# Prefix blocks in reverse order with one state sum in PSUM, repaced row loads, and an early first convolution column

## What was changed

The prefix blocks are taken from last to first. The decay of a block to the end of the prefix is then known when its keys are made: `nbP` is carried from block to block, and the keys are scaled to the end of the whole prefix. All 16 transposed key tiles and all 16 normed row tiles stay in SBUF (`pre_ktm`, whose eviction moves from ScalarE to VectorE), and one `pre_state` sums the 16 tiles in PSUM for each head, evicted once to bfloat16; `G32`, its read-modify-write per block and the cast in `pre_final_a` are gone. Pieces of `pre_state` are put into the last two rounds, beside `gate_a` and beside the first `gate_h`.

The transposed prefix blocks lie in the columns of `hT` that later hold main rows. The row ring has 8 buffers instead of 4; the rows of one block use six free weight slots. A block's loads are issued two rounds ahead, each block's behind the last load of the block before, the first behind the twelfth conditioning weight instead of the finished shift. One of the four eviction pairs in `norm_b` moves, in every second block, from ScalarE to VectorE. The constants of `setup_late` load after the rounds, but `wa` and `walpha` still early. The first convolution column's weights are requested ahead of the value weights, and its first five of ten pieces run before `pre_final_b`; the query weights wait for a row group.

```diff
         xnP, r_xnP = ring("xnP", B0, 2048, 16, "pre")
-        for o_, n_ in ((C0, 3), (C0 + 30720, 1)):
+        for o_, n_ in ((C0, 3), (C0 + 30720, 2), (D0 + 16384, 2), (D0 + 37888, 4)):
             xa, xb = ring("xnQ%d" % o_, o_, 2048, n_, "pre")
             xnP, r_xnP = xnP + xa, r_xnP + xb
-        NXN = 20
         hTp, r_hTp = [], []
-        for i in range(3):
-            o_ = D0 + 21504 + i * 8192
-            hTp.append(view(o_, 8192).rearrange("p (k t) -> p k t", k=KT))
-            r_hTp.append([mreg("hTp%d_%d" % (i, k), [(o_ + k * 1024, o_ + (k + 1) * 1024)], "pre") for k in range(KT)])
+        for c_ in (1536, 512, 1024):
+            hTp.append(hT[:, :, c_:c_ + 512])
+            r_hTp.append([mreg("hTp%d_%d" % (c_, k), [(A0 + (k * TX + c_) * 2, A0 + (k * TX + c_ + 512) * 2)], "pre") for k in range(KT)])
         S32 = view(D0 + 34816, 4096, F32).rearrange("p (h v) -> p h v", h=NH)
...
         r_Sbf = [mreg("Sbf_%d" % h, [(D0 + 38912 + h * 512, D0 + 38912 + (h + 1) * 512)], "gla") for h in range(NH)]
-        G32, r_G32 = ring("G32", C0 + 6144, 4096, NH, "pre", F32)
         kdP, r_kdP = [], []
...
             r_bcP.append([mreg("bcP%d_%d" % (i, h), [(o_ + h * 2048, o_ + (h + 1) * 2048)], "pre") for h in range(NH)])
-        kdtmP, r_kdtmP = ring("kdtmP", D0 + 16384, 1024, 5, "pre")
+        kdtmP, r_kdtmP = ring("kdtmP", C0 + 6144, 1024, 16, "pre")
         GT = view(C0 + 6144, 8192).rearrange("p (k d) -> p k d", k=KT)
...
         xin, r_xin = ring("xin", U0, 4096, 4, "xin", F32)
+        xin2, r_xin2 = ring("xinB", D0 + 21504, 4096, 4, "xin", F32)
+        xin, r_xin = xin + xin2, r_xin + r_xin2
+        for s_ in (9, 11, 0):
+            xin.append(wring[:, s_:s_ + 2, :].rearrange("p a b -> p (a b)").bitcast(F32))
+            r_xin.append(Reg("xinW%d" % s_))
+            overlap(r_xin[-1], wregs[s_])
+            overlap(r_xin[-1], wregs[s_ + 1])
         xnb_, r_xnb = ring("xnb", U0, 2048, 2, "late")
...
-        def wfm(part, i):
+        def wfm(part, i, after=()):
             s = wslot()
-            dma("pool", wring[:, s, :], wfm_d[FM_OFF[part] + i], reads=[], writes=[wregs[s]])
+            dma("pool", wring[:, s, :], wfm_d[FM_OFF[part] + i], reads=after, writes=[wregs[s]])
             return W(s)
...
             dma("sp", gn[:], gn_d[:, :], [], [r_gn])
-            dma("pool", wa[:], wa_d.rearrange("p (k c) -> p k c", c=16), [], [r_wa])
-            dma("pool", walpha[:], w_alpha[:, :], [], [r_walpha])
...
+        mdregs = []
...
                     ts(modT[:, mi, kk, :], psf(b)[:, 0:3], vecs[:, col:col + 1], None, ALU.add, None, [r_ps[b], r_vecs], [r_modT[mi]])
+                    mdregs.append(u.reg)
                     yield
...
             for j, (src, R) in enumerate(tiles):
-                xi = rot("xin", 4)
-                xo = rot("xnP", NXN)
+                xi = 8 + j if i == NPB + NG - 2 else rot("xin", 8)
+                xlast[0] = xi
+                xo = rot("xnP", 16) if i < NPB else 16 + rot("xnM", 11)
                 dma("sp", xin[xi][0:R, :], src, after, [r_xin[xi]])
...
                         rr = [r_ps[b], r_modT[1], r_modT[0]]
-                        if kp % 2 == 0:
+                        if kp == 0 or (kp == 2 and i % 2):
                             act(o_, i_, AF.Identity, rr, [dregs[k]], scale=modT[:, 1, k, seq:seq + 1], bias=modT[:, 0, k, seq:seq + 1])
...
             if i < NPB:
-                return [(xp[(i * 4 + j) * 128:(i * 4 + j + 1) * 128, :], 128) for j in range(4)]
+                return [(xp[((NPB - 1 - i) * 4 + j) * 128:((NPB - 1 - i) * 4 + j + 1) * 128, :], 128) for j in range(4)]
             return [(xm[t * 128:(t + 1) * 128, :], 128) if t < NPT else (xs[:, :], 64) for t in GTILES[i - NPB]]
...
                 yield
-            ts(nbP[:, st, :], bcP[st][:, :, 511], -1.0 / 16, None, ALU.mult, None, r_bcP[st], [r_nbP[st]])
-            act(deP[:, st, :], nbP[:, st, :], AF.Exp, [r_nbP[st]], [r_deP[st]])
+            if pb == 0:
+                ts(nbP[:, st, :], bcP[st][:, :, 511], -1.0 / 16, None, ALU.mult, None, r_bcP[st], [r_nbP[st]])
+            else:
+                stt(nbP[:, st, :], bcP[st][:, :, 511], -1.0 / 16, nbP[:, 1 - st, :], ALU.mult, ALU.add, r_bcP[st] + [r_nbP[1 - st]], [r_nbP[st]])
             yield
...
-        def pre_state(pb):
+        def pre_ktm(pb):
             st = pb % 2
-            kts = []
             for t in range(4):
-                ki = rot("kdtmP", 5)
-                kts.append(ki)
+                ki = pb * 4 + t
                 b = newbank()
                     tr(psb(b)[:, h * 128:(h + 1) * 128], kdP[st][:, h, t * 128:(t + 1) * 128], identb[:, :], [r_kdP[st][h], r_identb], [r_ps[b]])
-                act(kdtmP[ki], psb(b)[:, 0:512], AF.Copy, [r_ps[b]], [r_kdtmP[ki]])
-                if t % 2 == 1:
-                    yield
-            bk = newbank()
-            for h in range(NH):
-                for t in range(4):
-                    mm(psf(bk)[:, h:h + 1], kdtmP[kts[t]][:, h * 128:(h + 1) * 128], onesb[:, :], t == 0, t == 3, [r_kdtmP[kts[t]], r_onesb], [r_ps[bk]])
-            if pb == 0:
-                cp(ksum[:], psf(bk)[:, 0:4], [r_ps[bk]], [r_ksum])
-            else:
-                tt(ksum[:], ksum[:], deP[:, st, :], ALU.mult, [r_ksum, r_deP[st]], [r_ksum])
-                tt(ksum[:], psf(bk)[:, 0:4], ksum[:], ALU.add, [r_ps[bk], r_ksum], [r_ksum])
+                cp(kdtmP[ki], psb(b)[:, 0:512], [r_ps[b]], [r_kdtmP[ki]])
+                yield
+        def pre_state():
+            NT = NPB * 4
+            xs_ = [xts[j // 4][j % 4][0] for j in range(NT)]
             for h in range(NH):
                 for hf in range(2):
-                    for t in range(4):
-                        xo = xts[pb][t][0]
-                        mm(psf(b + hf), kdtmP[kts[t]][:, h * 128:(h + 1) * 128], xnP[xo][:, hf * 512:(hf + 1) * 512], t == 0, t == 3,
-                           [r_kdtmP[kts[t]], r_xnP[xo]], [r_ps[b + hf]])
-                if pb == 0:
-                    cp(G32[h], psf2(b), [r_ps[b], r_ps[b + 1]], [r_G32[h]])
-                else:
-                    stt(G32[h], G32[h], deP[:, st, h:h + 1], psf2(b), ALU.mult, ALU.add, [r_G32[h], r_deP[st], r_ps[b], r_ps[b + 1]], [r_G32[h]])
-                yield
+                    for j in range(NT):
+                        mm(psf(b + hf), kdtmP[j][:, h * 128:(h + 1) * 128], xnP[xs_[j]][:, hf * 512:(hf + 1) * 512], j == 0, j == NT - 1,
+                           [r_kdtmP[j], r_xnP[xs_[j]]], [r_ps[b + hf]])
+                        if j % 8 == 7:
+                            yield
+                    (act(Gbf[h][:, hf * 512:(hf + 1) * 512], psf(b + hf), AF.Copy, [r_ps[b + hf]], [r_Gbf[h]]) if hf else
+                     cp(Gbf[h][:, hf * 512:(hf + 1) * 512], psf(b + hf), [r_ps[b + hf]], [r_Gbf[h]]))
+            b = newbank()
+            for h in range(NH):
+                for j in range(NT):
+                    mm(psf(b)[:, h:h + 1], kdtmP[j][:, h * 128:(h + 1) * 128], onesb[:, :], j == 0, j == NT - 1, [r_kdtmP[j], r_onesb], [r_ps[b]])
+            cp(ksum[:], psf(b)[:, 0:4], [r_ps[b]], [r_ksum])
+            yield
         def pre_final_a():
-            for h in range(NH):
-                act(Gbf[h], G32[h], AF.Copy, [r_G32[h]], [r_Gbf[h]])
             for h in range(NH):
...
         run(norm_a(0))
-        setup_late()
+        dma("pool", wa[:], wa_d.rearrange("p (k c) -> p k c", c=16), [], [r_wa])
+        dma("pool", walpha[:], w_alpha[:, :], [], [r_walpha])
         run(mod_fm_gen([(0, 0, 0), (1, 1, 1)]))
...
             wk.append(u)
-        na1 = norm_a(1, [r_modT[0]])
-        next(na1)
+        NBK = NPB + NG
+        nas = [None] * NBK
+        def begin(i):
+            if i < NBK and nas[i] is None:
+                nas[i] = norm_a(i, ldafter[0])
+                next(nas[i])
+                ldafter[0] = [r_xin[xlast[0]]]
+        ldafter = [[mdregs[11]]]
+        begin(1)
+        begin(2)
         run(norm_t(0))
-        spread([(na1, 8), (pre_gate(0), 6)])
-        NBK = NPB + NG
-        for s_ in range(-1, NBK - 1):
+        cp(hT[:, :, TM:TX], hTp[0][:, :, 510:512], r_hTp[0], [r_hTh])
+        spread([(pre_gate(0), 6), (nas[1], 7)])
+        state = pre_state()
+        spread([(norm_t(1), 4), (pre_keys(0, wk), 4), (nas[2], 7)])
+        for s_ in range(0, NBK - 2):
             parts = []
+            begin(s_ + 3)
+            begin(s_ + 4)
+            parts.append((norm_t(s_ + 2), 4))
             if s_ + 3 < NBK:
-                parts.append((norm_a(s_ + 3), 8))
-            if s_ + 2 < NBK:
-                parts.append((norm_t(s_ + 2), 4))
-            if 0 <= s_ < NPB:
+                parts.append((nas[s_ + 3], 7))
+            if 0 < s_ < NPB:
                 parts.append((pre_keys(s_, wk), 4))
-            if 0 < s_ + 1 < NPB:
+            if s_ + 1 < NPB:
                 parts.append((pre_gate(s_ + 1), 6))
             if 0 <= s_ - 1 < NPB:
```

(27 more changed lines are left out.)

## What the kernel has to compute

```python
mod = (c @ w_mod + b_mod)[:, None, :]
sh1, sc1, g1, sh2, sc2, g2 = jnp.split(mod, N_MOD, axis=-1)
h = rmsnorm(x, norm1_g) * (1 + sc1) + sh1
z = h @ w_in
q, k, v, g, a, cb, cc, ch, ga, gb = split(z)
la = log_sigmoid(a @ w_alpha + b_alpha) / 16             # per head and key channel
S = exp(sum(la))*S + einsum('bjhd,bjhv->bhdv', k*exp(decay to the end), v)   # carried state
o = q S (causal, decayed); o = rmsnorm(o) * gla_norm_g * silu(g)
y_a = o @ w_gla_out
y_b = (cb * causal_conv(cc * ch)) @ w_conv_out
m = (sigmoid(ga) * y_a + sigmoid(gb) * y_b) @ w_o
x = x + g1 * m        # then RMSNorm, SwiGLU of width 2816, residual, final RMSNorm
```

## Where the time went without the edit

| | us |
|---|---|
| time, median of 3 runs | 1478.5 |
| profiled execution, its own time | 1476.27 |
| span of its slowest core (4) | 1474.7 |
| spans of the eight cores | 1464.9 to 1474.7 |
| TensorE matmul busy | 1332.5 (90%) |
| TensorE weight load busy | 695.0 (47%) |
| VectorE busy | 703.0 (48%) |
| ScalarE busy | 513.9 (35%) |

### One profiled run, no edit

The page is one execution under the profiler, slowest core; times in us unless marked ns, Lnnn a source line. Parts: engine busy times, 40 slices in busy tenths (PEclk is TensorE's granted clock), DMA queues, the critical chain, the costliest instruction groups (busy, mean ns, idle before and its releaser), DMA issues.

```text
span 1474.7 us, 22658 instructions; the slowest of 8 cores (1464.9 to 1474.7 us)
## 1 busy us (share of the span) xinstructions
PE 1332.5 (90%) x7660; PEld 695.0 (47%) x7660; DVE 703.0 (48%) x1256; ACT 513.9 (35%) x1139; POOL 109.1 (7%) x208
## 2 busy tenths in 40 slices
PE   1349879997999899989999999999999999999997
PEld 0214434543455455544454555455555445555543
DVE  1346657733475777764232332882222553222387
ACT  1357647532444445441221111792111001111233
POOL 3100000001000000010122001010000001000000
PEclk9879979998999999999999999999999999999999
DMA  9933211224111102161565512823222106212122
GB/s 181 157 121 110 86 37 16 47 26 58 44 24 20 19 13 31 15 103 19 88 98 90 92 29 38 255 30 58 44 37 36 15 1 94 43 30 44 44 115 107
DMA packets 42796, 92.65 MB, mean 63 GB/s; under 512 B 5206, under 2 KB 8166, under 8 KB 42684
## 3 DMA queue, kind: packets, MB, share of 16 engines
q0 software_dynamic: 29264, 53.02, 24.7%
q1 hardware_dynamic: 13420, 38.20, 7.7%
HBM read 133.95 MB, written 10.25 MB: 98 GB/s over the span
## 4 chain that ended last, share of the span: by engine, by line
PE 71%; ACT 9%; DVE 7%; issue 6%; DMA 5%; POOL 0%; DVEq 0%; ACTq 0%; POOLq 0%; SPq 0%
PE psum L462 69%; ACT sb_arena L445 5%; DMA sb_wring<-wfm 3%; DVE sb_arena L448 3%; ACT sb_tmpB L445 2%; PE psum L465 2%; DVE sb_arena L456 1%; DMA sb_arena<-xp 1%; DVE sb_tmpB L456 1%; ACT sb_rstd L445 1%; DMA sb_wring<-w_in 1%; DVE sb_arena L459 1%; DVE sb_arena L452 1%; DVEq L170 0%; DVE sb_arena L453 0%
## 5 line engine op out<-in xcount | busy, mean ns | idle before, releaser
L462 PE MATMUL psum<-sb_arena,sb_wring 128*128 128x384 bf16 (+3 forms) x4448 | 830.3, 345 | 7.0 <-DVE sb_arena L459 2.7
L462 PEld LDWEIGHTS psum<-sb_arena,sb_wring 128*128 128x128 bf16 x4448 | 428.3, 98 | 378.5 <-issue 35.5
L462 PE MATMUL psum<-sb_wring,sb_arena 128*128 128x512 bf16 (+2 forms) x1596 | 353.6, 380 | 16.2 <-DMA sb_wring<-w_in 8.7
L445 ACT ACTIVATE sb_tmpB<-psum 128x384 f32<-128x384 f32 (+1 forms) x264 | 140.0, 531 | 598.6 <-PE psum L462 570.4
L448 DVE TENSOR_TENSOR sb_arena<-psum,sb_tmpB 128x384 bf16<-128x384 f32 (+5 forms) x254 | 148.3, 587 | 312.9 <-PE psum L462 273.2
L462 PEld LDWEIGHTS psum<-sb_wring,sb_arena 128*128 128x128 bf16 (+1 forms) x1596 | 156.2, 99 | 198.9 <-issue 24.0
L435 POOL DMA_DIRECT2D sb_wring<-wfm x140 | 75.0, 543 | 752.5 <-PE psum L462 695.8
L448 DVE TENSOR_TENSOR sb_tmpB<-psum,sb_tmpB 128x384 f32<-128x384 f32 (+2 forms) x80 | 47.8, 598 | 168.3 <-PE psum L462 166.4
L445 ACT ACTIVATE sb_arena<-sb_arena 128x1024 bf16<-128x1024 f32 (+2 forms) x67 | 67.7, 1016 | 88.7 <-DVE sb_arena L448 60.3
L448 DVE TENSOR_TENSOR sb_arena<-psum,sb_arena 128x512 f32<-128x512 f32 (+3 forms) x108 | 75.2, 696 | 38.9 <-PE psum L462 36.1
L445 ACT ACTIVATE sb_arena<-psum,sb_modT 128x128 bf16<-128x128 bf16 (+3 forms) x152 | 66.0, 510 | 52.3 <-DVE sb_modT L456 29.6
(11 more groups left out here) (93 smaller groups left out, 589.5 us busy)
## 6 DMA issues: line engine op xcount, KB each, us to landing
sb_wring<-wfm POOLq DMA_DIRECT2D x140, 256.0 KB, 8.1
sb_arena<-xm SPq DMA_DIRECT2D x32, 512.0 KB, 4.9
sb_arena<-xp SPq DMA_DIRECT2D x16, 512.0 KB, 14.2
ym<-sb_arena SPq DMA_DIRECT2D x16, 512.0 KB, 2.7
sb_wring<-w_ffn_out POOLq DMA_DIRECT2D x22, 256.0 KB, 4.4
sb_wring<-w_in POOLq DMA_DIRECT2D x16, 256.0 KB, 11.7
sb_wring<-w_mod POOLq DMA_DIRECT2D x16, 256.0 KB, 11.6
sb_wring<-w_o POOLq DMA_DIRECT2D x8, 256.0 KB, 4.8
```

Of the source, the lines that this page charges most:

```text
L445: return P.op("act", lambda e: e.activation(out=out, in_=in_, func=func, **kw), reads=reads, writes=writes)
L462: return P.op("pe", lambda e: e.matmul(out, lhsT=lhsT, rhs=rhs, start=start, stop=stop), reads=reads, writes=writes)
```

## Timing with the edit

The kernel now needs 1.7% less time.

The changed kernel takes 1453.4 us (median) where the kernel before takes 1478.5: a ratio of 0.9829, 95% interval 0.9807 to 0.9852, 25 us. Executions in which one die ran at a lower clock and took longer (1507.6 and 1687.8 us of the changed kernel, 1605.0 us of the one before) are left out of all ratios.

What follows compares the result with a forecast made beforehand. In the first quarter TensorE was held by what feeds it, from about 80 us by engines and buffers, not bandwidth. Terms 13 + 13 + 3 + 4 = 33 us off 1478.5 gave 1445 us, range 1427 to 1466.

Steps and rivals of the forecast that it cites:

- The first term: Start of the prefix: block 1's rows, loaded only after the shift, cost a 14.22 us transfer; earlier loads save 13 us.
- The state sum: Prefix rounds: no read-modify-write on VectorE and state matmuls filling thin rounds and gate, part of 13 us saved.
- The convolution term: Wait for value weights, 12.67 us: 64 early convolution matmuls cover it, six value loads come late; 4 us net saved.
- The clock: Prefix rounds, windows from 60 to 100 us: fewer stretches at TensorE's lower granted clock save some 3 us.
- The way to a slower time: Prefix: rows delay last weights, sums hold PSUM banks, late value loads outlast convolution; about 1510 us, chance 0.04.

## Looking back

### Why the prediction was right in direction and range, and 8 us too low

The forecast was 1445 us, range 1427 to 1466; measured 1453.4. It gave a gain of over 2% the better chance (0.56, against 0.40 for within 2%), and that did not come: 0.9829 is 1.7%. It took four sums off: 13 us for the wait on a block's rows at the start, 13 us in the rounds of blocks plus 3 us of clock, 4 us for the convolution column put into the wait on the value weights.

**The main cause is the row loads.** With the loads alone put back as they were (four row buffers, each block issued in the round that scales it, block 1 behind the shift) and everything else as changed, the kernel took 0.9989 of the time before, so 23.7 of the 25 us were gone. The forecast named the loads, but as one of several reasons, and looked for them at the start. Of the 22.2 us by which the queries begin later in that run, 3.7 are there at the first transposes, 6.6 when the last prefix block's decay input is done, and 22.1 when all rows, the main ones last, are transposed: 15.5 us arise in the thin rounds of main rows, where one transfer of 14.51 us left TensorE 0.50 us busy in 10.

**The price of the loads depends on the rest.** Without the state sum, late constants and early convolution, the same loads (with the earlier keys of block 0) were worth 13 us, 0.9950 to 0.9861. The change itself made late rows dearer: it takes the state matmuls out of the prefix rounds, which then cover less of a transfer, and it makes the query weights wait, which moves nine weight loads from about 39 to 57 us to about 134 to 155 us, into the main rows. With four buffers the state sum so cost 11 us (0.9917 to 0.9993), and in all four runs with four buffers and the weights so moved a transfer of main rows of 12.06 to 15.12 us stands in the chain of waits, begun between 151 and 163 us; with eight the rows are requested before the weights, and none of that length is there. That the shorter rounds are what the sum costs was argued, not tried by itself. Nor was the wait of the query weights taken out of the changed kernel, so how much of the 23.7 us is a collision that this wait brought about stays open.

**The first term named the wrong block, and came out near its size by luck.** The prediction held a transfer of prefix rows of 14.22 us, in the chain of waits of the kernel before, to be block 1's, loaded late because of the shift, and took 13 us off. It was block 2's: its buffers came free only when block 1 had been scaled, at 64.7 us. ScalarE was given the squares of block 2 ahead of half of block 1's evictions, so that TensorE waited 12.03 us for block 1 until block 2's rows had landed (kernel before, core 4):

```profile
79.01 1.06 ACT L445 ACTIVATE sb_arena<-sb_arena 128x1024 bf16<-128x1024 f32 x1 [8.95 <-DMA sb_arena<-xp]
...
83.82 1.43 ACT L445 ACTIVATE sb_arena<-psum,sb_modT 128x512 bf16<-128x512 bf16 x2
```

```profile
84.73 1.25 PE L462 MATMUL psum<-sb_arena,sb_wa 128*16 128x512 bf16 x2 [12.03 <-ACT sb_arena L445]
```

And its length came from the weights: in a kernel with the loads of before, it took 13.65 us where the query weights were requested at once and 6.47 us where they waited. The line that makes them wait was in the diff, and no term of the sum had it. The start still gave 12.7 us (block 1's decay input done at 75.2 us instead of 87.9), near the 13 that were said. With the old loads put back into the changed kernel that mark comes at 78.8 us, so the loads made 3.6 us of it; the loading of constant tables after the rounds made 1.5 (76.7 us with that undone); the wait of the query weights made 7.6 in the kernel with the old loads (82.0 us with it, 89.6 without). These are three different kernels, so that the parts add up is no proof of them. And 6.6 of the 12.7 us were there before block 1 came in: the first transposes start at 41.8 us instead of 48.4, though block 1's rows are now issued later (32.9 us instead of 30.2, cores 7 and 4). The late constants gave some 4 us of the time, at the edge of what could be measured; they were not in the sum either.

**The state sum was mis-sized: this is the step that failed.** The prediction said that no read-modify-write of the state, and state matmuls in the thin rounds, would save part of 13 us in the rounds. With the state summed per block again, as a plain add, the kernel took 1451.5 us, 0.9816 (0.9798 to 0.9833): no gain, at most a small loss. The adds are VectorE's, and there was room for them: with them back it was busy 84.76 of the 120 us from 80 to 200 us, without them 73.27, and the kernel was no slower. The matmuls are the same in number wherever they stand: the rounds got shorter, the gates got longer by the pieces put there, so that the single sum won 2.6 us by the first query and lost 5.5 behind it. With the whole of the prefix stage, 23.1 us were gained by the time of the first query where 29 had been summed; 12.7 of them are the start's, so the rounds and the gates gave 10.4 where 16 had been said.

**The convolution term was right.** 4 us were said, 3.8 us came back when the column was started after the value weights, and 3.7 of them were there at the start of the merge stage. The 12.67 us that the forecast read as TensorE's wait are the transfer in the chain; TensorE's own waits for these weights sum to 8.7 us in the kernel before. With the early column they came to 5.0 us, against 9.1 with the column late, though the transfer in the chain grew from 13.08 to 20.08 us: six loads are issued there instead of three, as the forecast had it.

**The clock** moved both ways in the two windows that its 3 us were read from: 60 to 80 us is granted 0.76 after and 0.59 before, 80 to 100 us 0.61 after and 0.68 before; over 80 to 200 us it is 0.86 and 0.87 (cores 7 and 4). What this is worth was not priced by a run.

**The way to a slower time** (PSUM banks held by the sums, first rows delaying the last weights) did not come about: conditioning and first transposes came 6.6 us earlier. Part of it, that the pieces of the change can turn against each other, was there in another form: the new state sum with the old four buffers cost 11 us.

### What to carry to other kernels

Ask of every transfer in the chain which buffer it waited for and what else was on the queues at that moment: here deeper and earlier row loads did more than all the rearranged arithmetic. When one part of a change makes a stage shorter or moves a prefetch, look for the transfers that this stage used to hide; here the new state sum was worth nothing with the deep ring and cost 11 us without it. Undoing one part in the changed kernel prices it beside the others, not by itself: here the same loads came to 13 or to 24 us.

### What was not expected of the hardware

A prefetch of weights that ran ahead on GpSimd's queue stretched the row loads of another queue to double: 6.47 us for the first rows of block 2 with that queue quiet, 13.65 us behind nine weight loads, issued from 39 to 59 us, whose first use, the queries, came only at 213.3 us. From 60 to 85 us the packets of GpSimd's queue took 60.2% of the 16 engines' time in the second kernel, and in the first it moved none. The Trainium skill, page "DMA: Bandwidth & Descriptors", section "Issuing engines are not separate DMA queues", says that transfers started from different engines run on the same 16 DMA engines and interleave; the two runs agree with it.

Left open: how much of the 5.8 us of the kernel with reverse order and moved evictions alone belongs to which of the two, and why the stage from the queries to the merge is some microseconds longer with the single state sum (672.3 - 193.8 = 478.5 us, against 669.4 - 196.4 = 473.0 us with the state per block; with four buffers 480.1 against 472.4). TensorE's granted clock from 340 to 420 us is 0.87 to 0.93 on the eight cores with the single sum and 0.91 to 0.96 with the state per block, which may be part of it.
